# Norm chain between the stages: the diagonal, the residual's transfers and the constants change engines or places

### What is the reference?

```python
for layer in range(2):
    h = rmsnorm(x, mix_pre_g[layer])
    m = even_mixer(h, ...) if layer % 2 == 0 else odd_mixer(h, ...)   # attention + pooling; LRU
    x = x + rmsnorm(m, mix_post_g[layer])
    h = rmsnorm(x, ffn_pre_g[layer])
    x = x + rmsnorm(swiglu(h, w_gate, w_up, w_down), ffn_post_g[layer])
# second block: mLSTM branch and S5 branch, gated and merged
xn = rmsnorm_2(x, norm_pre_g)
merged = g[..., :D] * mlstm_branch(...) @ w_a_out + g[..., D:] * s5_branch(...) @ w_b_out
x = x + rmsnorm_2(merged @ w_o, norm_post_g)
```

### What was edited?

The diagonal is made by GpSimd behind its additions (by ScalarE in b0), and VectorE only inverts the root. In b2, b3 and b4 the loads of the residual and its stores move from ScalarE's to SyncE's queue, with the first four weight chunks of the next stage ahead of them. The constants move from the end of attention into the first block of the first FFN. Their temporary tiles, and some waits and DMA calls of the stages, move along.

```diff
+            elif adds:                       # in sp(e) of boundary
+                load_chunks(e, seam[0], seam[1], seam[1] + 4)
+                for w, v in room:
+                    e.wait_ge(w, v)
+                wait(e, "x_stored", 0)
+                e.wait_ge(gains_stored, 16)
+                fetch(e, 0)
+                e.dma_start(G[:, :], gains_dram[GAINS.index(post):GAINS.index(post) + 1, :].broadcast_to([P, S])).then_inc(q["gain"], 16)
+                fetch(e, 1)
+                fetch(e, 2)
+                for i in range(KT):
+                    wait(e, "x_made", i + 1)
+                    if i + 3 < KT:
+                        fetch(e, i + 3)
+                    e.dma_start(x_dram[i, :, :], Y[:, i, :]).then_inc(q["x_stored"], 16)
...
-                    e.dma_start(x_dram[i, :, :], Y[:, i, :]).then_inc(q["x_stored"], 16)
-                if post and i + 3 < KT:
+                if burst and pre:
+                    store(i)
+                if burst and i + 3 < KT:
                     fetch(e, i + 3)
...
+            def diagonal(i):                 # ScalarE, used in b0
+                wait(e, "inverted", i + 1)
+                e.activation(diag[:, i, :], ident[:, :], ACT.Copy, scale=entry(5, i)).then_inc(q["turn_ready"], 1)
...
+            def diagonal(i):                 # GpSimd, b1 to b4
+                wait(e, "inverted", i + 1)
+                e.tensor_tensor(diag[:, i, :], ident[:, :], entry(5, i).broadcast_to([P, P]), ALU.mult).then_inc(q["turn_ready"], 1)
...
+            for g in groups:
+                for i in g:
+                    if not by_dve(i):
+                        x_add(i)
+                    if pre and i > g[0]:
+                        diagonal(i - 1)
+                if burst and g[0] == 0:
+                    out["splits"](e)
+                    splits(0, 2)
+                if pre:
+                    diagonal(g[-1])
...
             def turning(i):                  # VectorE
                 wait(e, "x_root", i + 1)
-                o(e.reciprocal(entry(5, i), entry(4, i)))
-                e.tensor_scalar(diag[:, i, :], ident[:, :], entry(5, i), None, ALU.mult).then_inc(q["turn_ready"], 1)
+                e.reciprocal(entry(5, i), entry(4, i)).then_inc(q["inverted"], 1)
...
-            pl["act"](e)                     # end of act(e) of fox (attention)
...
-            pl["dve"](e)                     # end of dve(e) of fox
...
+            if l == 0:                       # act(e) of ffn
+                pl["act"](e)
             act_block(e, B, 0, first, 0, 0)
...
+            if l == 0:                       # dve(e) of ffn
+                pl["angles"](e)
             dve_block(e, B, 0, first, 0, 0)
+            if l == 0:
+                pl["rotated"](e)
             dve_steps(e)(e.memset(Y[:, :, :], 0.0))
```

More of the change, by code:

```diff
@@ L382, in block_program, with boundary @@
     boundary_counts = {}
-    def boundary(tag, post, pre, out=None, free=(), seam=None, at=(57856, 70144, 74240, 8192, 12288)):
+    def boundary(tag, post, pre, out=None, free=(), room=(), seam=None, at=(57856, 70144, 74240, 8192, 12288)):
         adds, burst = bool(out) and out["adds"], bool(out) and not out["adds"]
@@ L399, in boundary @@
                       squared=n_post + n_pre, y_root=n_post, x_root=n_pre, y_scaled=n_post, x_made=KT if pre else KT - 2, x_made_dve=0 if pre else 2,
-                      turn_ready=n_pre, turned=2 * n_pre or KT, h_hi=2 * n_pre or KT // 2, h_low=2 * n_pre or KT // 2, x_stored=16 * KT)
+                      inverted=n_pre, turn_ready=n_pre, turned=2 * n_pre or KT, h_hi=2 * n_pre or KT // 2, h_low=2 * n_pre or KT // 2, x_stored=16 * KT)
         b = {n: boundary_counts.get(n, 0) for n in totals}
@@ L470, in x_root, with store @@
                     e.activation(entry(4, i), entry(3, i), ACT.Sqrt, scale=1.0 / D, bias=eps_col[:, :]).then_inc(q["x_root"], 1)
-                    e.dma_start(x_dram[i, :, :], Y[:, i, :]).then_inc(q["x_stored"], 16)
-                if post and i + 3 < KT:
+                if burst and pre:
+                    store(i)
+                if burst and i + 3 < KT:
                     fetch(e, i + 3)
+            def store(i):
+                e.dma_start(x_dram[i, :, :], Y[:, i, :]).then_inc(q["x_stored"], 16)
+            def diagonal(i):
+                wait(e, "inverted", i + 1)
+                e.activation(diag[:, i, :], ident[:, :], ACT.Copy, scale=entry(5, i)).then_inc(q["turn_ready"], 1)
             def high(h, k):
@@ L482, in act @@
                     x_root(i)
+                    if i:
+                        diagonal(i - 1)
+                diagonal(3)
                 for k in range(5):
                     high(0, k)
+                for i in range(4):
+                    store(i)
                 for i in range(4, KT):
@@ L488, in act @@
                         high(0, i + 1)
+                    if i > 4:
+                        diagonal(i - 1)
+                diagonal(KT - 1)
                 for k in range(KT):
                     high(1, k)
+                    if k < 4:
+                        store(k + 4)
                 return
             todo = [(h, k) for h in range(2) for k in range(KT)] if pre else []
[L493 to L496, removed]
+            if burst:
+                e.wait_ge(gains_stored, 16)
+                e.dma_start(G[:, :], gains_dram[GAINS.index(post):GAINS.index(post) + 1, :].broadcast_to([P, S])).then_inc(q["gain"], 16)
+                for i in range(3):
+                    fetch(e, i)
             for g in groups:
@@ L500, in act @@
                         y_root(g[n])
+                    if burst and pre and g[-1] == KT - 1 and n >= len(g) - 1:
+                        for _ in range(2):
+                            high(*todo.pop(0))
                     if n >= 2:
                         x_root(g[n - 2])
-                    if pre and g[-1] == KT - 1 and n >= (len(g) - 2 if adds else len(g) - 1):
+                    if adds and n >= len(g) - 2:
                         for _ in range(max(1, n - len(g) + 1)):
@@ L597, in pool @@
         def pool(e):
-            for w, v in free:
-                e.wait_ge(w, v)
             def x_add(i):
@@ L608, in splits @@
                     split_chunks(e, seam[0], seam[1] + first, seam[1] + last)
+            if not post:
+                for w, v in free:
+                    e.wait_ge(w, v)
+                splits(0, 3)
+                return
             if adds:
                 splits(0, 2)
[L612 to L621, removed]
+            for w, v in free:
+                e.wait_ge(w, v)
+            for g in groups:
[3 more added lines that the diff above has]
+                    if pre and i > g[0]:
+                        diagonal(i - 1)
+                if burst and g[0] == 0:
[3 more added lines that the diff above has]
+                    diagonal(g[-1])
             splits(2, 3)
@@ L669, in dve @@
                     low(0, i)
-                for i in range(4, KT):
-                    turning(i)
+                    if i > 4:
+                        turning(i - 1)
+                turning(KT - 1)
                 for k in range(KT):
@@ L1243, in sp @@
         def sp(e):
-            for s, v in slot_free:
-                e.wait_ge(s, v)
-            for name in (first, loop, tail):
+            if l == 0:
+                for s, v in slot_free:
+                    e.wait_ge(s, v)
+                load_chunks(e, first)
+            for name in (loop, tail):
                 load_chunks(e, name)
@@ L1287, in prelude @@
             ("pre_e24", [P, 24], F32), ("pre_n24", [P, 24], F32), ("pre_r24", [P, 24], F32), ("pre_bits", [P, 24], mybir.dt.int32),
-            ("pre_s8", [P, 8], F32), ("pre_p8", [P, 8], F32), ("pre_u16", [P, 16], F32), ("pre_v16", [P, 16], F32), keep=16384)
+            ("pre_s8", [P, 8], F32), ("pre_p8", [P, 8], F32), ("pre_u16", [P, 16], F32), ("pre_v16", [P, 16], F32), keep=26624)
         e8, t16 = e24[:, 0:8], e24[:, 8:24]
@@ L1309, in exponential, with angles @@
             o(e.scalar_tensor_tensor(out, rest, 1.0, two_k.bitcast(F32), ALU.add, ALU.mult))
-        def dve(e):
+        def angles(e):
             o = dve_steps(e)
@@ L1343, in dve, with rotated @@
             e.tensor_scalar(small[:, :, :], small[:, :, :], -1.0, 1.5707963267948966, ALU.mult, ALU.add).then_inc(sem("angles_made"), 1)
+        def rotated(e):
+            o = dve_steps(e)
             e.wait_ge(sem("rotations_made"), 2)
@@ L1366, in act @@
             e.activation(rot_re[:, :, :], small[:, :, :], ACT.Sin).then_inc(sem("rotations_made"), 1)
-        return dict(dve=dve, act=act)
+        return dict(angles=angles, rotated=rotated, act=act)
     def lru(tmp_free):
@@ L1530, in sp @@
         def sp(e):
-            for name in (first, loop, tail):
+            load_chunks(e, first, 4)
+            for name in (loop, tail):
                 load_chunks(e, name)
@@ L1672, in sp @@
         def sp(e):
```

(11 more changed lines are left out.)

### Where does the old version spend its time?

The page is one execution under the profiler, slowest core; times in us unless marked ns, Lnnn a source line. Parts: engine busy times, 40 slices in busy tenths (PEclk is TensorE's granted clock), DMA queues, the critical chain, the costliest instruction groups (busy, mean ns, idle before and its releaser), DMA issues. The chain is left out here.

```text
span 3730.9 us, 39655 instructions
## 1 busy us (share of the span) xinstructions
PE 3430.9 (92%) x15717; PEld 2797.7 (75%) x15717; DVE 1823.3 (49%) x1853; ACT 772.4 (21%) x1119; POOL 1470.9 (39%) x691
## 2 busy tenths in 40 slices
PE   8999789999999979977999999988977989989898
PEld 6777677888888867756888888877765777767686
DVE  3444454232323477766423232369655666565542
ACT  4333323000000134233000000031111313122111
POOL 3112654343433444434434343447542322413255
PEclk9999899999999989988999999989988999999999
DMA  4110032111111221113111111132213110111133
GB/s 149 40 29 26 23 130 68 51 45 51 45 50 51 73 96 40 45 45 113 51 51 45 51 45 51 54 117 83 68 40 116 51 41 24 53 28 48 28 119 107
DMA packets 244362, 227.87 MB, mean 61 GB/s; under 512 B 8941, under 2 KB 206229, under 8 KB 244265
## 3 DMA queue, kind: packets, MB, share of 16 engines
q1 hardware_dynamic: 217152, 153.61, 14.1%
q10 hardware_dynamic: 27112, 72.93, 5.5%
HBM read 188.65 MB, written 33.64 MB: 60 GB/s over the span
## 5 line engine op out<-in xcount | busy, mean ns | idle before, releaser
L344 POOL TENSOR_TENSOR w_hi<-raw,one_col 128x1024 fp32r<-128x1024 f32 x275 | 544.1, 1979 | 1982.7 <-PE ps L358 1857.0
L356 PE MATMUL ps<-H_hi,w_hi 128*128 128x512 f32 x2720 | 1090.3, 401 | 55.5 <-ACT lru_T L1464 13.4
L358 PE MATMUL ps<-H_hi,w_lo 128*128 128x512 f32 x2720 | 1067.7, 393 | 0.0
L357 PE MATMUL ps<-H_lo,w_hi 128*128 128x512 f32 x2720 | 1067.1, 392 | 0.0
L346 POOL TENSOR_TENSOR w_lo<-raw,w_hi 128x1024 fp32r<-128x1024 f32 x275 | 693.2, 2521 | 21.6
L356 PEld LDWEIGHTS ps<-H_hi,w_hi 128*128 128x128 f32 x2720 | 516.8, 190 | 167.5 <-issue 21.0
L358 PEld LDWEIGHTS ps<-H_hi,w_lo 128*128 128x128 f32 x2720 | 515.5, 190 | 109.6
L357 PEld LDWEIGHTS ps<-H_lo,w_hi 128*128 128x128 f32 x2720 | 516.9, 190 | 102.4 <-issue 1.9
L356 PE MATMUL ps<-w_hi,ffn_f_hi 128*128 128x512 f32 x704 | 274.1, 389 | 0.0
L357 PE MATMUL ps<-w_lo,ffn_f_hi 128*128 128x512 f32 x704 | 273.9, 389 | 0.0
L358 PE MATMUL ps<-w_hi,ffn_f_lo 128*128 128x512 f32 x704 | 273.9, 389 | 0.0
(11 more groups left out here) (454 smaller groups left out, 4828.9 us busy)
## 6 DMA issues: line engine op xcount, KB each, us to landing
raw<-in_w_in SPq DMA_DIRECT2D x49, 512.0 KB
raw<-in_ffn_w_gate SPq DMA_DIRECT2D x44, 512.0 KB
raw<-in_ffn_w_up SPq DMA_DIRECT2D x44, 512.0 KB
raw<-in_ffn_w_down SPq DMA_DIRECT2D x44, 512.0 KB
x_dram<-Y ACTq DMA_DIRECT2D x40, 512.0 KB, 2.9
b_X<-x_dram ACTq DMA_DIRECT2D x40, 512.0 KB, 4.2
raw<-in_ev_w_in SPq DMA_DIRECT2D x17, 512.0 KB
raw<-in_od_w_in SPq DMA_DIRECT2D x16, 512.0 KB
```

The costliest lines, as they stand in the source:

```text
L344: pool.tensor_tensor(w_hi[s][:, :n], raw[s][:, :n], one_col[:, :].broadcast_to([P, n]), ALU.mult).then_inc(split_hi, 1)
L356: pe.matmul(o, l_hi, r_hi, start=first, stop=False)
L357: pe.matmul(o, l_hi, r_lo, start=False, stop=False)
L358: return pe.matmul(o, l_lo, r_hi, start=False, stop=last)
```

### What were the times without the change?

| what | value |
|---|---|
| time, median of 3 runs (lowest to highest) | 3734.55 us (3733.2 to 3738.94) |
| the profiled execution's own time | 3733.05 us |
| its span in the profile | 3730.9 us |
| TensorE busy | 3430.9 us, 92% |
| VectorE busy | 1823.3 us, 49% |
| GpSimd busy | 1470.9 us, 39% |
| ScalarE busy | 772.4 us, 21% |
| mean granted TensorE clock | 0.962 |

### Did it help?

New time over old: 0.9957, so close to no change.

The changed kernel takes 3718.88 us (median of 6 runs, 3715.6 to 3720.81) against 3734.12 us; the ratio is 0.9957, with a 95% interval of 0.9944 to 0.9969. The direction is as forecast; the size is not, and the time lies outside the range.

A forecast was written before the change was run, and what follows sets the result against it. It took TensorE (92% busy) to bound the kernel, so only its waits could be won: 3734.5 - 34 (three chains) - 5 (constants moved) - 1 (first chain) + 3 (first FFN) = about 3697 us, range 3684 to 3711.

The forecast's parts named there:

- The cause of the gain: In the chain after the LRU, VectorE's diagonal takes 2.40 us, beginning and ending with GpSimd's 2.35 us addition; 0.29 where GpSimd idles.
- the three chains: After either FFN and the LRU, TensorE waits about 11.5 us each for the diagonal; forecast gain 11.5 each, 34 in all.
- The step that failed first: In those chains, VectorE keeps 2.8 us of work per tile, ScalarE about 3.0; forecast 3.1 us a tile, from 5.03.
- five or six tiles of a chain: Tiles whose diagonal lies ahead of TensorE's steady work; about 2 us less on each, 11.5 us per chain.
- The second step that failed: The only charge against the gains: 3 us, for constants ahead of the first FFN gate on VectorE.
- 5 us gained where attention ends: Between attention and first FFN, TensorE idles 5.4 us for the first scaled tile; moving the constants returns about 5 us.
- 3 us paid in the first FFN: Constants chain some 25 us; TensorE has about 27 us of own work, gate and Sin want 5 more: 3 charged.
- The first chain: First norm chain, where TensorE waits about 5.7 us for the diagonal: gains about 1 us.
- The way to the slower side: GpSimd's in-order diagonals and SyncE's ordered stores delay every stage's weights, constants stall first FFN: about 3745 us; slower 0.02.
- The part of it on constants: In that slower case, constants stretched by GpSimd's dense splits stall the first FFN by 30 us or more.

### Why the gain was 15 us and not 37

**The cause of the gain was right: the diagonal held VectorE up for the length of GpSimd's addition, and moving it off is the gain.** Before, this 128x128 instruction took 2.40 us beside the addition of 2.35 us. With the diagonals put back on VectorE and all else as changed, the kernel took 3742.86 us, 22 us more than the change by the ratios (1.0017 against 0.9957), and the three chains behind either FFN and behind the LRU gave 1.1 us instead of 24.5, by the start of the same matmul in two traces.

**The step that failed first: that the other work of a tile keeps its durations once the diagonal has left, 2.8 us on VectorE and 3.1 us a tile. This is the main cause of the smaller gain: a tile took 3.99 us.** The scaling by the gain was entered at 1.28 us. It was that short only because the diagonal had pushed it into a gap of GpSimd. In the changed kernel it starts while GpSimd adds the tile before, and takes 2.69 us. Its end comes 1.08 us behind the addition's end in the changed kernel, 1.08 us with the diagonals on ScalarE, and 1.08 us with the addition halved. So the tile is a loop of two engines that take turns, addition 2.40 + rest of the scaling 1.08 + reciprocal and diagonal 0.5 = 3.98 us. With the diagonal on ScalarE a tile took 3.58 us (the kernel 3711.99 us), with half of the addition left out 2.90 us (the kernel 3696.7 us). The three chains gave 24.5 us instead of 34. This was to be read before: in the trace before, the same scaling took 2.12 us where it met a GpSimd split, ending 1.10 us behind it, and 1.28 us where GpSimd stood idle:

```profile
2447.23 3.27 POOL L346 TENSOR_TENSOR w_lo<-raw,w_hi 128x1024 fp32r<-128x1024 f32 x1
...
2449.48 2.12 DVE L636 SCALAR_TENSOR_TENSOR Y<-Y,b_stat,b_G 128x1024 f32<-128x1024 f32 x1
...
2460.74 2.36 POOL L604 TENSOR_TENSOR Y<-Y,b_X 128x1024 f32<-128x1024 f32 x1 [1.16 <-DVE Y L636]
...
2464.42 1.28 DVE L636 SCALAR_TENSOR_TENSOR Y<-Y,b_stat,b_G 128x1024 f32<-128x1024 f32 x1
```

A second size was off the other way and hid part of this. The forecast let a shorter tile count for five or six tiles of a chain. In the runs it counted for seven to eight: 8.2 us a chain for tiles 1.04 us shorter, 10.4 for 1.45 with the diagonal on ScalarE, 15.7 for 2.13 with half of the addition left out. At 7.5 tiles, 3.1 us a tile would have been worth about 43 us in the three chains (an estimate from these figures), not 34.

The Trainium skill, in the page "SBUF — State Buffer", section "Who interferes with whom", says that a VectorE instruction with two SBUF inputs contends with a GpSimd instruction that reads SBUF, and that the later one stands still until the first is done. The trace agrees for the scaling, with the 1.08 us above. The same section says that a VectorE instruction with one SBUF input, outside the two-port modes (which, it says, contend too), does not contend; here too the trace agrees, since the addition from PSUM takes 1.20 us beside GpSimd, and the scaling of b1, which reads its tile from PSUM, 1.28 us beside the addition. The diagonal itself reads one tile and a column, and was held all the same, 2.40 us for 0.29; no run here shows in which mode it ran.

**The second step that failed: that nothing else of the change costs more than 3 us.** Three places cost 14.8 us.
- The constants. The forecast had 5 us gained where attention ends and 3 us paid in the first FFN. The gain came, 4.8 us: TensorE took up the first scaled tile 7.9 us earlier, and lost 3.1 of them to the second. But VectorE then made them from 609.0 to 633.4 us, the first tanh of the FFN came at 636.67 us against 618.76 us before, and TensorE waited 4.4 us, after which its matmuls took 0.63 us instead of 0.39 (granted clock one half, 1.2 GHz). That cost 7.0 us where 3 were forecast, 4.4 of wait and 2.6 of lower clock, for which the forecast had no term. The length of the constants, 24.4 us, was as forecast (25); what was sized too low is what comes behind them. With the constants at their old place the kernel took 3717.84 us, no different from the change. The mechanism was foreseen and its price was not, and so the move came to nothing.
- The LRU gave 6.4 us back, and none was forecast. GpSimd's first splits of the chain behind the LRU were moved ahead of its wait for the LRU's result, a step of the change that the shortened diff does not show and the forecast has no term for. They ran beside VectorE's last steps there, which took 2.73, 2.17 and 2.06 us for 1.23, 1.22 and 0.81. With these splits alone put back behind the wait, TensorE's wait fell from 30.0 to 26.3 us, its next matmul came 4.1 us earlier, the last one 3.9 us earlier, and the kernel took 3712.28 us. Earlier in the LRU, 4.5 us went where TensorE waited 5.2 us instead of 3.0 for the gates, and then ran at a granted clock of one half (1.2 GHz) where it had been 1.00 before (2.4 GHz); some 2 us of all this came back within the stage. With the diagonals back on VectorE and all else as changed, this wait was 3.0 us again at a clock of 1.00, and in the change and the other five experiments it was 5.2 us. So this loss goes with the moved diagonals and belongs against their gain; by what path they reach it is not shown.
- In the chain between attention and the first FFN, behind its entry, 1.4 us were lost. ScalarE's new order there puts two high parts ahead of a root. With the old order TensorE's waits in that stretch fell from 8.0 to 6.2 us and it gained 1.1 us there; the total, 3715.74 us, is not apart from the change's beyond noise.

**The first chain** gave about 1 us at its start, as forecast, but the lead was gone by the end of attention.

**The way to the slower side**, queues and splits that delay weights, did not happen: TensorE's waits for splits were 7.3 us before and 4.9 us after. The part of it on constants happened, with 4.4 us of wait instead of 30.

In numbers: forecast 34 + 5 + 1 - 3 = 37 us; by the matmuls' starts 24.5 (three chains) + 4.8 (entry of the chain behind attention) - 7.0 (constants in the FFN) - 6.4 (LRU) - 1.4 (rest of that chain) + 2.6 (the rest) = 17.1 us between the two profiled executions, and 15.2 us between the medians.

### What carries over to other kernels?

When an instruction that was held up by another engine is moved away, the next one that can be held may move into its place. Before counting the gain, go through every instruction of the loop, look for its longest duration beside the other engine, and price it by that and not by its shortest one; here the trace before held both. Reading two tiles of SBUF is a sign, but not the only one: the diagonal and the LRU's TENSOR_SCALAR read one tile and a column, and were held too. Work moved earlier on an engine that "idles" is not free either: look at what runs on its neighbour at the place where it lands.

### What did the runs show of the hardware that was not expected?

- VectorE's scaling of 128x1024 float32 (two SBUF inputs) takes 1.28 us alone, and ends 1.08 us after the end of a GpSimd addition that it met, whether that lasts 2.40 us (it then took 2.69 or 2.27 us) or 1.30 us (1.59 us).
- The hold-up reaches tiny instructions as well: nine TENSOR_SCALAR of 128x16 took 1.85 us together in the trace before, where GpSimd was idle, and 5.61 us in the changed kernel beside GpSimd's splits of the first FFN.
- Both engines pay: beside VectorE's last steps of the LRU, GpSimd's splits took 3.87 and 3.21 us, against 1.90 and 2.40 us elsewhere.
- GpSimd makes a 128x128 diagonal in 0.40 us and ScalarE in 0.39 us; VectorE took 0.29 us where GpSimd was idle, and 2.4 us beside its addition.
